# The gated product of a recurrent block moved from GpSimd to VectorE

**Trace summary.** How to read it: one execution, slowest core, us unless ns; L and a number is a source line. 1 busy time by engine, 2 the same in 40 slices (tenths; PEclk the granted TensorE clock), 3 DMA queues, 4 the chain that set the end, 5 groups by cost and what they waited for, 6 DMA issues and landing times.

```text
span 2605.2 us, 34818 instructions; the slowest of 8 cores (2590.0 to 2605.2 us)
## 1 busy us (share of the span) xinstructions
PE 2136.5 (82%) x11666; PEld 1066.5 (41%) x11852; DVE 1113.8 (43%) x1423; ACT 1117.9 (43%) x2027; POOL 668.4 (26%) x618
## 2 busy tenths in 40 slices
PE   3679466647888888889999998787588889999998
PEld 1234255533333344444444443333244444444443
DVE  4466466655444334641121211788544642222111
ACT  3344377744333454752122211777564752122111
POOL 2233155531000141330041012344341430031002
PEclk9789678778888999999999999899799999999999
DMA  9153122216000450416402310343650405412411
GB/s 206 13 52 31 34 34 34 35 27 178 1 1 1 74 105 13 73 26 110 80 17 51 72 33 6 45 68 47 107 102 9 78 18 112 85 57 57 81 41 57
DMA packets 91892, 147.93 MB, mean 57 GB/s; under 512 B 31981, under 2 KB 56557, under 8 KB 86087
## 3 DMA queue, kind: packets, MB, share of 16 engines
q0 software_dynamic: 74320, 99.64, 24.2%
q1 hardware_dynamic: 17399, 46.05, 6.4%
HBM read 235.81 MB, written 8.45 MB: 94 GB/s over the span
## 4 chain that ended last, share of the span: by engine, by line
PE 67%; DVE 10%; ACT 9%; issue 8%; DMA 2%; POOL 2%; SPq 0%; POOLq 0%; ACTq 0%; DVEq 0%
PE ps L309 61%; PE ps L1032 1%; PE ps L1779 1%; PE ps L1778 1%; ACT PT L2109 1%; DVE tops L1861 1%; DVE xc_g L999 1%; DMA xs_f<-x 1%; ACT Pb_y L1321 1%; DMA wx<-o_w_in 1%; DVE xc L2800 1%; ACT junk L421 1%; ACT Qb_y L1330 1%; DVE xc L2765 1%; PE ps L2310 1%
## 5 line engine op out<-in xcount | busy, mean ns | idle before, releaser
L309 PE MATMUL ps<-hT,wgu 128*128 128x512 bf16 x2760 | 607.2, 380 | 9.2 <-ACT hT L2373 5.3
L309 PEld LDWEIGHTS ps<-hT,wgu 128*128 128x128 bf16 x2816 | 275.6, 98 | 340.1 <-issue 9.7
L2425 DVE TENSOR_TENSOR actT<-tmp,ps 128x512 bf16<-128x512 f32 x176 | 121.1, 688 | 484.6 <-PE ps L309 479.4
L442 POOL TENSOR_TENSOR x<-x,tmp 128x1024 f32<-128x1024 f32 x96 | 237.0, 2471 | 339.0 <-DVE tmp L435 339.0
L309 PE MATMUL ps<-wout,actT 128*128 128x512 bf16 x1378 | 305.2, 379 | 5.6 <-DVE actT L2425 4.0
L2390 ACT ACTIVATE tmp<-ps 128x512 f32<-128x512 f32 x176 | 105.2, 598 | 462.7 <-PE ps L309 462.7
L435 DVE SCALAR_TENSOR_TENSOR tmp<-ps,rs,gain 128x1024 f32<-128x1024 f32 x64 | 82.0, 1283 | 342.5 <-ACT rs L426 342.5
L309 PEld LDWEIGHTS ps<-wout,actT 128*128 128x128 bf16 x1408 | 136.9, 98 | 167.7 <-issue 5.8
L421 ACT ACTIVATE junk<-ps 128x1024 bf16<-128x1024 f32 x64 | 65.6, 1025 | 310.2 <-PE ps L309 309.4
L2244 POOL DMA_DIRECT2D wgu<-ffn_w_in x44 | 25.0, 569 | 510.4 <-PE ps L309 510.4
L309 PE MATMUL ps<-VW,PT 128*128 128x512 bf16 x498 | 114.9, 379 | 34.5 <-ACT PT L2109 29.7
(11 more groups left out here) (325 smaller groups left out, 3723.8 us busy)
## 6 DMA issues: line engine op xcount, KB each, us to landing
wgu<-ffn_w_in POOLq DMA_DIRECT2D x44, 1024.0 KB, 8.4
xs_f<-x SPq DMA_DIRECT2D x16, 512.0 KB, 15.3
gR_x<-gates SPq DMA_DIRECT2D x32, 256.0 KB, 5.4
x<-x SPq DMA_DIRECT2D x4, 2048.0 KB, 19.4
y<-x SPq DMA_DIRECT2D x16, 512.0 KB, 2.6
gain<-norm_gains SPq DMA_DIRECT2D x12, 512.0 KB, 4.8
wsl_g<-e_w_in POOLq DMA_DIRECT2D x24, 256.0 KB, 5.4
wout<-ffn_w_out POOLq DMA_DIRECT2D x2, 2816.0 KB, 30.7
```

What stands on the lines that cost most here:

```text
L309: ins = pe.matmul(out, a, b, start=(i == 0), stop=(i == len(pairs) - 1))
L442: pool.tensor_tensor(out=k.x[:, t, :], in0=k.x[:, t, :], in1=tmp[i % 2], op=ALU.add).then_inc(S("pool_x").sem, S("pool_x").up(st, t))
L2425: dve.tensor_tensor(out=k.actT[:, fc, tb * 512:(tb + 1) * 512], in0=k.sgate[n % 2], in1=bank(k, (n % 2) * 2 + 1), op=ALU.mult).then_inc(ac ...
```

**Starting point.**

- median of 3 executions: 2606.31 us (2602.64 to 2622.27)
- profiled execution, its own time: 2606.67 us
- its span, slowest core: 2605.2 us
- spans of the eight cores: 2590.0 to 2605.2 us
- busy: TensorE (PE), VectorE (DVE): 2136.5 us (82%), 1113.8 us (43%)
- busy: ScalarE (ACT), GpSimd (POOL): 1117.9 us (43%), 668.4 us (26%)
- the products on GpSimd (L2491): 16 of them, 20.9 us + 17.1 us busy
- recurrent stage, VectorE busy in 1786.00 to 1812.00 us: 22.73 us of 26.00
- the same stretch, TensorE and ScalarE busy: 19.47 us and 19.10 us

**Computes.**

```python
def rglru_mixer(h, w_in, conv_w, conv_b, gate_a_w, gate_a_b, gate_x_w, gate_x_b,
                a_param, w_out):
    xb, yb = jnp.split(h @ w_in, 2, axis=-1)
    gate = jax.nn.gelu(yb)
    xb = causal_conv(xb, conv_w) + conv_b
    ...
    r = sigmoid(xr @ gate_a_w + gate_a_b)          # 4 blocks of 256 channels
    i = sigmoid(xr @ gate_x_w + gate_x_b)
    log_a = -LRU_C * r * jax.nn.softplus(-a_param)
    a = jnp.exp(log_a)
    u = jnp.sqrt(-jnp.expm1(2.0 * log_a)) * (i * xb)
    _, hs = lax.associative_scan(_lru_combine, (a, u), axis=1)
    return (hs * gate) @ w_out
```

**Modification.** GpSimd's two products per unit are dropped. VectorE makes the same two products, with the same operands and output tile, right behind both scans of the unit and ahead of the conv taps of the unit after next. The two waits of ScalarE that guard the buffers now look at VectorE's count in place of GpSimd's. The first product of the second half waits for the last read of `r_hT[0]`, whose memory `mT[1]` reuses.

```diff
@@ pool_lru
-        for c in range(2):
-            pool.wait_ge(v.sem, v.at("scan", u, c))
-            pool.wait_ge(a.sem, a.at("gelu", u, c))
-            pool.tensor_tensor(out=k.mT[hf][:, 2 * n + c, :], in0=k.u_xc[u % 3][c], in1=k.u_g1[c],
-                               op=ALU.mult).then_inc(g.sem, g.up("m", u, c))
@@ act_lru
             if u:
-                act.wait_ge(g.sem, g.at("m", u - 1, c))
+                act.wait_ge(v.sem, v.at("m", u - 1, c))
@@ act_lru_tap
-    a, g = S("lru_act"), S("lru_pool")
+    a, v = S("lru_act"), S("lru_dve")
     if u >= 3:
-        act.wait_ge(g.sem, g.at("m", u - 3, c))
+        act.wait_ge(v.sem, v.at("m", u - 3, c))
@@ dve_lru, behind the loop over c that holds the scans
+        for c in range(2):
+            dve.wait_ge(a.sem, a.at("gelu", u, c))
+            dve.wait_ge(v.sem, v.at("scan", u, c))
+            if hf == 1 and c == 0 and n == 0:
+                dve.wait_ge(S("lru_pe").sem, S("lru_pe").at("Y", u - 1, 1))
+            dve.tensor_tensor(out=k.mT[hf][:, 2 * n + c, :], in0=k.u_xc[u % 3][c], in1=k.u_g1[c],
+                              op=ALU.mult).then_inc(v.sem, v.up("m", u, c))
```

**Estimate beforehand.** The prediction took VectorE to bound the recurrent stage: 4.0 us added over six units, less about 1.5 us back at the stage's end, gave +2.5 us and 2608 us, with a range of 2600 to 2615 us.

**Effect.** The kernel needs nearly the same time, 0.48% more.

The changed kernel takes 2623.59 us (median of 20 executions, 2605.23 to 2755.71), the kernel before 2607.37 us (20 executions, 2602.64 to 2930.55). The ratio is 1.0048, with a 95% interval from 1.0031 to 1.0064; it leaves out executions in which the cores of a whole die are disturbed.

A forecast was written before the change was run, and what follows sets the result against it.

The forecast's parts named there:

- the end of the sum: Whole kernel: the change adds +2.5 us, a tenth of a per cent, within the scatter of executions.
- VectorE bounds the stage: Recurrent stage: VectorE sets the time, idling in a second-half unit of about 25.2 us only 2.00 us for the sqrt.
- a wait of TensorE fills slack: Recurrent stage: TensorE's 3.42 us wait for wx ends well before its result is needed, so removing it gains little.
- the gain nor the loss that the prediction allowed for the earlier loads: Recurrent stage: gain, three waits of about 3.4 us vanish, 2600 us; loss, load issue delays VectorE perhaps 1 us a unit.
- The collision: Recurrent stage: GpSimd's first product costs VectorE's multiply 1.9 us (first half) or scan 1.7 us (second); the second product costs nothing.
- The sum of the stage: Recurrent stage: six units add 4.0 us on VectorE, about 1.5 us comes back at the end, together +2.5 us.
- not 2.5: Recurrent stage, each unit: the two products added to VectorE cost 2.5 us with semaphores, from 1.23 us each.
- not 4.0: Recurrent stage, six units that count: 4 x 0.6 us in the first half plus 2 x 0.8 us in the second.
- 1.5 was forecast: Recurrent stage's end: final scan 1.7 us shorter, two products (2.5 us) replace GpSimd's 2.12 us product and hand-over; about 1.5 us back.

**Why the prediction was wrong.**

The forecast was 2608 us, with 2600 to 2615 us as its range; the recorded median is 2623.59 us.

**The main cause of the measured 16 us is a lower granted clock on pairs of neighbouring cores, which in the profiled execution set in long before the stage that the change touches.** In the profiled execution cores 2 and 3 are granted 0.81, between the two levels of 1.2 and 2.4 GHz, from 894 to 1055 us and again from 1804 to 1963 us, and take 2632.0 and 2633.3 us, while the other six take 2589.6 to 2609.2 us, against 2590.0 to 2605.2 us for the eight before. The first stretch alone costs core 2 16 us. The metric is the slowest core, so one such pair sets it. Call it a pair when two neighbours both have a mean granted clock under 0.915 in an execution. Of the 17 compared executions behind the result, 14 had a pair and took 2617.89 to 2634.45 us; the three without took 2605.23, 2609.92 and 2610.39 us, beside a median of 2607.37 us for the kernel before. That these other pairs came from stretches at 0.81 too is inferred from their mean clocks, since one execution of that occasion was profiled.

The changed kernel, measured again as it is on three later occasions, had a pair in 3 of 32 executions, the kernel before in 3 of 64, and the medians of the compared executions then differ by 2.5, 2.6 and 2.7 us (2609.0 and 2606.5; 2611.7 and 2609.1; 2612.0 and 2609.3). Of the recorded 16 us, about 2.6 are the change's own work and the rest belongs to the pairs of that occasion.

The Trainium skill, "TensorE: Matmul & The Clock Gate", part 1, describes a third state of 13/16 of the clock, a peak-current limit that takes the whole die. The level agrees with the 0.81 here; the extent doesn't, since cores 2 and 3 have it and cores 0 and 1 of the same die show 1.00 at the same time.

**Did the change bring the pairs?** For the first stretch in the profiled execution it can't have by its work: 894 us is 744 us before the stage in which it lies begins, and up to there both programs issue the same instructions. Nor does what TensorE did before that fall tell the two kernels apart: from 860 to 900 us core 2 was busy 17.3 and 17.2 us in 20, the same core of the kernel before 17.4 and 17.1 us; the DMA share from 880 to 900 us was 0.71 and 0.62; and the kernel before then had 1.00 from 900 to 940 us. The second stretch begins inside the recurrent stage, so there the question is open in principle. For the change speaks the first occasion: 14 of 17 executions with a pair, where at least 13 of the 20 of the kernel before, at 2608.52 us or less, can have had none. Against it: the same program then had none in 11 and none in 10 executions, and on the one later occasion that had pairs, both kernels had three (of 11 and of 21), too few to exclude a small effect. What made 14 of 17 on the first occasion is not settled.

**The step that failed** is the end of the sum: "+2.5 us, a tenth of a per cent, within what executions scatter". It has no term for a pair of cores granted a lower clock, and so puts at nothing what measured 16 us for one stretch; the range of 2600 to 2615 us rests on this. It took the slowest core for one that runs like the rest. The times of before held a warning: one of three was 2622.27 us, 16 to 20 us over the other two, and the range left it out. Whether a pair made that one long is not known, since its clocks are not kept.

**VectorE bounds the stage, and a wait of TensorE fills slack: right.** The stage in question is the recurrent one, in which the change lies. TensorE had waited 3.4 us in a unit for wx, the weights of the conv's input. With the loads early and the products left on GpSimd the stage took 240.95 us, against 240.7 before, and with the products on VectorE and the loads held back 243.25 us, against 243.3 with them early. So neither the gain nor the loss that the prediction allowed for the earlier loads came. The profile's chain of waits had put 6 us of this load on the path three times, and taking the wait away shortened nothing. With each product made twice on VectorE the stage took 258.9 us, 15.5 us more.

**The collision: right.** The prediction said that a product on GpSimd lengthens what VectorE does beside it. Beside VectorE's multiply or scan, which read two operands from SBUF, it cost VectorE 1.92 us in the first half (3.14 against 1.22) and 1.68 us in the second (4.03 against 2.35); beside the conv, which reads one operand from PSUM, nothing (4.03 us with it, 4.05 us without). Both losses went away with the change, and with the first product alone put back on GpSimd the stage rose from 243.3 to 248.3 us. The Trainium skill, "SBUF — State Buffer", section "SBUF: two separate sides", says that GpSimd and a VectorE instruction with two SBUF inputs take an exclusive lock on a shared port pair, and that the later one waits for the whole instruction. The trace agrees: when VectorE's multiply was issued, 2.06 us of the GpSimd product were left, and 1.88 us at the scan, a little more than the 1.9 and 1.7 us that VectorE lost. One such overlap is left in both kernels: on core 0 VectorE's first pair of elementwise steps takes 3.2 us in six of eight units, where GpSimd makes the bf16 copy beside it, and 2.34 us without.

**The sum of the stage: +2.5 us forecast, +2.6 measured, partly by luck.** Two products cost 2.33 to 2.36 us and not 2.5, so the last unit's multiply starts 3.1 us later and not 4.0 (231.1 against 228.0 us after the stage's start). At the end 1.7 us come back, where 1.5 was forecast, and the last product ends 1.4 us later (240.6 against 239.2). The other 1.2 us come from a term that the sum doesn't have, the hand-over from the last product to the next stage. It was 1.5 us on most cores before and is 0.8 to 5.1 us, median 2.7, on the 30 profiled cores of the changed kernel without a stretch at 0.81. Its releaser is GpSimd, whose last instruction, the load of the output weights, was over on core 0 11 us before VectorE's last product ended. The next stage starts 13.5 to 17.7 us after the issue of that load. In the kernel with doubled products, VectorE ends 15.9 us after that issue and the hand-over is 0.1 us on six of eight cores. So GpSimd's end of stage, behind its last load, is the new limit; that it waits for this load's descriptors in particular is my reading, and was not taken apart.

**What to carry to other kernels.**

Where the metric is the slowest of several cores, look at span and granted clock of every core before any explanation from the code, and compare the same stage on cores with equal grants: here that gave +2.1 to +2.7 us in each of the four profiles of the changed kernel, while the total said anything from +1.5 to +16. An engine swap that ends a collision is priced as the product's new cost less the stretch it had put on the neighbour's instructions (2.35 less 1.7 to 1.9 us a unit). It pays where the added work is under that stretch: for the first product (1.2 against 1.7 to 1.9), by this price, and not for the second, whose old place beside the conv cost nothing. No run moved the first product alone, so that such a kernel would be faster than before is an estimate from these numbers. When the last compute leaves an engine, check what else holds that engine's end of stage.

**What the runs showed of the hardware that was not expected.**

- A granted clock of 0.81 on two neighbouring cores at once, for about 160 us each time, while the other two cores of the die showed 1.00. It cost 16 us in one stretch. Executions with a pair of cores under 0.915 occur with both kernels, and their number went from 14 of 17 to 0 of 11 with the same program on another occasion.
- After the issue of GpSimd's last weight load its end of stage comes 13.5 to 17.7 us later, and this varies by over 4 us from core to core; products on GpSimd had mostly hidden it, since the stage's length before was within 0.2 us on six of eight cores.
- With the loads issued earlier, VectorE's "1 - a2" pair (one SBUF input), 1.28 us in every unit of core 0 before, took 1.28 to 1.40 us in six units and 1.70 and 1.85 us in the other two. In the kernel with the products on GpSimd and the loads early it took 1.32 us in the unit looked at, where GpSimd issued loads beside it. With the loads held back the stage was no shorter (243.25 against 243.3 us), so this cost the stage nothing that shows.
